# Sparse decode: each 1 MB gather of selected-branch rows made into four of 2 KB rows

## Chip, cores and metric

The kernel runs on 1 core of one Trainium2 chip. The metric is the device time of one execution in microseconds (us); lower is better.

## What is computed

One inference step of one layer of a hybrid decoder: a prompt of 256 tokens, and 8 decode sequences of 4 new tokens, each with 2048 cached rows. The layer mixes tokens in two ways, NSA (8 query heads, 2 key/value heads) and FoX (8 heads), merges them through gates, and ends in a convolutional feed-forward part. What the change touches is the selected-block branch of NSA for the decode sequences. Cut to what matters:

```
score   = where(forced, 1e6, where(avail, p_slc, -1))      # one score for each 64-row block
_, idx  = top_k(score, 16)
kg, vg  = kb[bi, gi, idx], vb[bi, gi, idx]                  # keys and values of the 16 blocks
lg      = einsum('bqgrd,bgqksd->bgrqks', q, kg) * scale - slope * dist
pr      = masked_softmax(lg, dist >= 0)
o       = einsum('bgrqn,bgqnd->bqgrd', pr, vg)
```

The cached rows `cache_sel_k` and `cache_sel_v` lie in pages of 128 rows, each row 2 x 64 floats (512 B). `page_table` says which pages belong to a sequence.

## The kernel before

The kernel is a row of stages (`c.stage()`, line 170 on). At the end of a stage every engine drains and all meet in a barrier (lines 183 and 186 of the profile); no engine starts the next stage before. Each engine has its own program, written out in order, and they meet through semaphores.

The stage of the change is `stage_nsa_decode` (line 1186 on). It handles the 8 sequences in two halves of four (`B4 = 4`, the index b). The kernel does not gather single blocks: it reads all 2048 cached rows of a sequence, partition p holding the 16 rows (`SLOTS`) from 16p on, and masks the blocks that are not selected with a large negative number in the logits (L1456). One gather on POOL's queue, an indirect DMA with one index for each partition, brings one sequence's keys or values: 128 rows of 8 KB, 1 MB, into a tile `stream_rows`. Tiles 0 to 3 hold the keys of a half, 4 to 7 the values. The index is in `eighth_row` (which eighth of a page). A second table of indices, `fox_row[:, k, :]` = 4 * eighth_row + k (L313), is there for FoX, whose rows are larger, so that its gathers take a quarter of the slots at a time.

The order on POOL around the change:

- at the end of `stage_compress`, when the last chunk has been turned (L921): `gather_sel_keys` for half 0, four gathers (L774). They are issued ahead of the stage's barrier, and POOL's part in the barrier stands behind them.
- in `stage_nsa_decode`: a wait for the constants `consts_select`, then four value gathers of half 0 (L1244);
- a wait until all keys of half 0 are turned (`kturn`, 20 signals), then four key gathers of half 1 (L774 by L1241);
- a wait for the third product of half 0 (`pv`), then four value gathers of half 1 (L1244) and eight gathers of `past_logf`, 128 rows of 512 B each (L1249);
- a wait until all keys of half 1 are turned, then the first four FoX gathers (L1180).

TensorE's order in a half: three small products with the new tokens and the compressed keys (L1296 to L1298), a gate sum (L1303), then five blocks of keys, the window's and four of the selected branch (four slots each). Of each block, 16 transposes (`turn`, L1284, four for each b, then one signal `kturn`), four copies from PSUM into `keys_turned` by DVE (L1365, b = 0 and 2) and ACT (L1376, b = 1 and 3), and four products with the queries (L1317); a block's transposes of b wait for the copy of b of the block before, since they share its bank. After that come the softmax (L1385 on ACT), the transposes of the probabilities (L1340) and the products with the values (L1353): first the window's, then the selected branch's, 17 tiles of four matmuls. DVE adds distances to logits (L1397), ranks the blocks (L1444 to L1453) and merges the branches (L1471 to L1477).

The two waits that the change alters, both on TensorE:

```
pe.wait_ge(k_in[b], 16 * (half + 1))                              # turn, L1276: keys of sequence b
pe.wait_ge(v_in if br == "sel" else wv_in, 64 * (half + 1))       # L1345: values, all four sequences
```

SyncE loads the window's keys and values (L1264) and the constants.

Of the kernel before, what the change touches and what calls it, by code (L numbers as in the profile page):

```python
# [29 lines left out]
KVW = NG * HD  # L30
# [9 lines left out]
SLOTS = 16  # L40
# [729 lines left out]

def gather_sel_keys(c, half, b):

    table = c.d["cache_sel_k"][0].rearrange("n (e s) g h -> (n e) (s g h)", s=SLOTS)
    c.nc.gpsimd.indirect_dma_start(c.stream[b][:, :], None, table,  # L774
                                   bass.IndirectOffsetOnAxis(ap=c.eighth_row[:, half * 4 + b:half * 4 + b + 1], axis=0)).then_inc(c.sel_k_in[b], 16)


class ChunkInputs:
# [405 lines left out]
def stage_nsa_decode(c):  # L1184
# [3 lines left out]
    nc, d = c.nc, c.d  # L1188
    B4 = 4
# [6 lines left out]
    with c.stage() as ctx:  # L1196
# [18 lines left out]
        load_select = c.constants("select", ctx, select_in)  # L1215
        far = c.sb("later_slots_distances", [P, (SLOTS - 4) * P], ctx=ctx)
        k_in = c.sel_k_in
        v_in, wk_in, wv_in = c.sem("sel_v_in"), c.sem("win_k_in"), c.sem("win_v_in")
        tail, kturn, kcopy = c.sem("nsa_tail_logits"), c.sem("nsa_keys_turned"), [c.sem(f"nsa_keys_copied_{e}") for e in "va"]
        qk, lcopy = c.sem("nsa_logits_ready"), c.sem("nsa_logits_copied")  # L1220
        shift, exps = {b: c.sem(f"nsa_{b}_max_ready") for b in W}, {b: c.sem(f"nsa_{b}_exp_ready") for b in W}
# [8 lines left out]
        def prob_fills():  # L1230

            return [("win", 0, 4, 0), ("win", 4, 1, 1), ("sel", 0, 4, 2), ("sel", 4, 4, 3), ("sel", 8, 4, 0), ("sel", 12, 4, 1), ("sel", 16, 1, 2)]

        @block.gpsimd
        def _(pool):
            pool.wait_ge(select_in, 16)
            for half in range(2):
                if half:
                    pool.wait_ge(kturn, B4 * U)
                    for b in range(B4):  # L1240
                        gather_sel_keys(c, 1, b)  # L1241
                    pool.wait_ge(pv, 3)
                for b in range(B4):
                    nc.gpsimd.indirect_dma_start(c.stream[B4 + b][:, :], None, d["cache_sel_v"][0].rearrange("n (e s) g h -> (n e) (s g h)", s=SLOTS),  # L1244
                                                 bass.IndirectOffsetOnAxis(ap=c.eighth_row[:, half * 4 + b:half * 4 + b + 1], axis=0)
                                                 ).then_inc(v_in, 16)

            for b in range(DB):
                nc.gpsimd.indirect_dma_start(c.past_logf[:, b].rearrange("p s h -> p (s h)"), None,  # L1249
                                             d["cache_fox_logf"][0].rearrange("n (e s) h -> (n e) (s h)", s=SLOTS),  # L1250
                                             bass.IndirectOffsetOnAxis(ap=c.eighth_row[:, b:b + 1], axis=0)).then_inc(c.past_logf_in, 16)
            pool.wait_ge(kturn, 2 * B4 * U)
            for n in range(B4):
                gather_fox_rows(c, n)
# [13 lines left out]
        def turn(pe, half, u):  # L1268

            br, k = units[u]  # L1270
            n = half * U + u
            for b in range(B4):
                if br == "win":
                    pe.wait_ge(wk_in, 64 * (half + 1))
                else:
                    pe.wait_ge(k_in[b], 16 * (half + 1))  # L1276
                if n:
                    pe.wait_ge(kcopy[b % 2], 2 * n - 1 + b // 2)
                if u == 0 and half:
                    pe.wait_ge(pcopy[0], 4)  # L1280
                    pe.wait_ge(pcopy[1], 3)
                for s in range(4):
                    src = wk[:, b, s, :] if br == "win" else kraw[b][:, 4 * k + s, :]
                    ins = nc.tensor.transpose(c.ps[b][:, s * P:(s + 1) * P], src, c.k("ident"))  # L1284
                ins.then_inc(kturn, 1)

        @block.tensor
        def _(pe):
            for half in range(2):

                if half:
                    pe.wait_ge(lcopy, U + 1)
                for b in range(B4):
                    q = c.qb[:, half * 4 + b, :]
                    rows = slice(32 * b, 32 * b + 32)
                    nc.tensor.matmul(c.ps[4][rows, 0:P], q, c.kT[:, 0, 2, :], start=True, stop=True)  # L1296
                    nc.tensor.matmul(c.ps[4][rows, P:2 * P], q, c.kT[:, 1, 2, :], start=True, stop=True)
                    ins = nc.tensor.matmul(c.ps[4][rows, 2 * P:3 * P], q, c.kcT[:, (half * 4 + b) * NCH:(half * 4 + b + 1) * NCH], start=True, stop=True)  # L1298
                ins.then_inc(tail, 1)

                if half:
                    pe.wait_ge(out_copy, 1)
                nc.tensor.matmul(c.ps[6][:, 2 * P:2 * P + 24], c.k("tokenrow")[:, half * P:(half + 1) * P],  # L1303
                                 c.kept[:, c.kept_at["ng"][0]:c.kept_at["ng"][0] + 24], start=True, stop=True).then_inc(gates_sum, 1)
                turn(pe, half, 0)
                for u in range(U):
                    n = half * U + u
                    if u + 1 < U:
                        turn(pe, half, u + 1)
                    pe.wait_ge(kcopy[0], 2 * (n + 1))  # L1310
                    pe.wait_ge(kcopy[1], 2 * (n + 1))
                    if u < 2:
                        pe.wait_ge(lcopy, half * (U + 1) + 1 if u == 1 else half * (U + 1))
                    else:
                        pe.wait_ge(lcopy, half * (U + 1) + u)
                    for b in range(B4):
                        ins = nc.tensor.matmul(c.ps[5 - u % 2][32 * b:32 * b + 32, :], c.qb[:, half * 4 + b, :], kT[n % 2][:, b, :], start=True, stop=True)  # L1317
                    ins.then_inc(qk, 1)
                    if u == 2:

                        pe.wait_ge(select_in, 16)
                        pe.wait_ge(cprob, half + 1)
                        nc.tensor.matmul(c.ps[6][:, 0:P], c.k("groupsum"), L["cmp"][:, :], start=True, stop=True).then_inc(score_sum, 1)
                        nc.tensor.transpose(c.ps[7][:, 3 * P:4 * P], L["cmp"][:, :], c.k("ident")).then_inc(cturn, 1)
                pe.wait_ge(ccopy, half + 1)
                if half:
                    pe.wait_ge(mrg, 3)
                for b in range(B4):
                    ins = nc.tensor.matmul(c.ps[7][32 * b:32 * b + 32, 0:P], pT["cmp"][:, 32 * b:32 * b + 32], c.vc[:, half * 4 + b, :], start=True, stop=True)
                ins.then_inc(pv, 1)  # L1330
                for f, (br, t0, n, bank) in enumerate(prob_fills()):
                    if t0 == 0:
                        pe.wait_ge(exps[br], half + 1)
                    if f >= 4:
                        e = f % 2
                        pe.wait_ge(pcopy[e], half * (4 - e) + (f - 4) // 2 + 1)
                    else:
                        pe.wait_ge(kcopy[bank % 2], 2 * U * (half + 1))
                    for s in range(n):
                        ins = nc.tensor.transpose(c.ps[bank][:, s * P:(s + 1) * P], L[br][:, (t0 + s) * P:(t0 + s + 1) * P], c.k("ident"))  # L1340
                    ins.then_inc(pturn, 1)
                for br, tiles, lo, done in (("win", 5, P, (1, 1)), ("sel", 17, 2 * P, (4, 3))):
                    pe.wait_ge(pcopy[0], half * 4 + done[0])
                    pe.wait_ge(pcopy[1], half * 3 + done[1])
                    pe.wait_ge(v_in if br == "sel" else wv_in, 64 * (half + 1))  # L1345
                    new = c.kept_at["sv" if br == "sel" else "wv"][0]
                    for s in range(tiles):
                        for b in range(B4):
                            if s == tiles - 1:
                                v = c.kept[:, new:new + KVW]  # L1350
                            else:
                                v = vraw[b][:, s, :] if br == "sel" else wv[:, b, s, :]
                            ins = nc.tensor.matmul(c.ps[7][32 * b:32 * b + 32, lo:lo + P], pT[br][:, s * P + 32 * b:s * P + 32 * b + 32], v,  # L1353
                                                   start=(s == 0), stop=(s == tiles - 1))
                    ins.then_inc(pv, 1)
                pe.wait_ge(out_ready, half + 1)
                nc.tensor.transpose(c.ps[6][:, P:2 * P], o[:, :], c.k("ident")).then_inc(out_turn, 1)
# [1066 lines left out]
```

## Time and profile before

| What | us |
|---|---|
| median of 3 runs | 1048.14 |
| lowest and highest of them | 1047.03, 1055.07 |
| the profiled execution | 1047.93 |
| its span in the trace | 1045.8 |
| TensorE busy with matmuls in it | 877.8 (84%) |
| VectorE (DVE), ScalarE (ACT), GpSimd (POOL) busy | 538.8, 355.5, 143.3 |

All positions below are us from the start of the span. PE is TensorE's matmul row and PEld its weight load, SP is SyncE; a q behind an engine's name is its sequencer, which runs waits and barriers. PEclk is the granted clock of TensorE as a share of full speed. A row of the timeline gives the start, the length, the engine, the line, the operation, the tile written and those read, how many instructions were merged in it, and in brackets how long the engine had been idle before it and what ended that.

### The profile page before, as it was taken

How to read it: one execution, taken by the hardware profiler on the slowest of the kernel's cores; microseconds unless marked ns; L12 is line 12 of the kernel's file. 1: busy time of each engine (PE TensorE's matmuls, PEld its weight loads, DVE VectorE, ACT ScalarE, POOL GpSimd, SP SyncE). 2: the span in 40 equal slices, each digit the busy share in tenths (PEclk: the TensorE clock that was granted, in tenths of full speed). 3: DMA queues.
4: the chain of work that ended last, by engine and by line, in shares of the span. 5: the costliest groups of instructions: out<-in, count | busy, mean ns of one | idle time of the engine just before them, and what ended most of it. 6: DMA issues, size and time to landing. Idle time of an engine off the chain costs nothing. (4 is left out here: it accounts for less than half of the span.)

```text
span 1045.8 us, 18213 instructions
## 1 busy us (share of the span) xinstructions
PE 877.8 (84%) x7327; PEld 725.6 (69%) x7327; DVE 538.8 (52%) x950; ACT 355.5 (34%) x605; POOL 143.3 (14%) x221
## 2 busy tenths in 40 slices
PE   2999358889999865556888887799997999999997
PEld 1888147879899754435666452399956898888885
DVE  5443658643424646475445240355555665665654
ACT  3231555442424222121233220244324434434431
POOL 0000300011120111412222432000000111111010
PEclk9899689999999976778999998899998999999999
DMA  5441583045422485546787999697514435535511
GB/s 194 133 147 55 168 226 117 2 133 138 154 82 82 162 311 199 206 161 256 293 322 282 396 425 416 203 241 217 160 68 161 160 122 164 197 120 177 184 40 54
DMA packets 95962, 191.68 MB, mean 183 GB/s; under 512 B 7418, under 2 KB 74778, under 8 KB 83514
## 3 DMA queue, kind: packets, MB, share of 16 engines
q1 hardware_dynamic: 80060, 87.45, 27.5%
q0 software_dynamic: 14544, 102.90, 25.4%
q8 instruction: 46, 0.75, 0.3%
q10 hardware_dynamic: 1296, 0.45, 0.2%
q14 instruction: 16, 0.13, 0.0%
HBM read 187.30 MB, written 7.64 MB: 186 GB/s over the span
## 5 line engine op out<-in xcount | busy, mean ns | idle before, releaser
L227 PE MATMUL banks<-tokens_turned_high,w_gates_high 128*128 128x288 f32 x320 | 96.0, 300 | 3.8 <-PEq L186 2.3
L229 PE MATMUL banks<-tokens_turned_high,w_gates_low 128*128 128x288 f32 x320 | 96.0, 300 | 0.0
L228 PE MATMUL banks<-tokens_turned_low,w_gates_high 128*128 128x288 f32 x320 | 94.6, 296 | 0.0
L958 PE MATMUL banks<-chunks_turned_high,cmp_w_high 64*128 64x256 f32 (+1 forms) x512 | 77.9, 296 | 5.3 <-DVE cmp_w_low L220 2.7
L1556 PE MATMUL banks<-consts_base,stream_rows 128*128 128x128 f32 x512 | 63.4, 287 | 14.9 <-DVE fox_keys_turned L1657 10.9
L958 PE MATMUL banks<-chunks_turned_low,cmp_w_high 64*128 64x256 f32 (+1 forms) x512 | 74.5, 283 | 0.0
L958 PE MATMUL banks<-chunks_turned_high,cmp_w_low 64*128 64x256 f32 (+1 forms) x512 | 74.2, 282 | 0.0
L1556 PEld LDWEIGHTS banks<-consts_base,stream_rows 128*128 128x128 f32 x512 | 60.3, 148 | 19.5 <-issue 18.5
L1669 ACT ACTIVATE fox_keys_turned<-banks 128x512 f32<-128x512 f32 x64 | 37.4, 597 | 96.5 <-PE banks L1633 58.6
L227 PEld LDWEIGHTS banks<-tokens_turned_high,w_gates_high 128*128 128x128 f32 x320 | 61.4, 192 | 4.8 <-issue 2.7
L220 DVE TENSOR_TENSOR chunks_turned_low<-banks,chunks_turned_high 128x512 fp32r<-128x512 f32 x64 | 41.1, 684 | 41.6 <-ACT chunks_turned_high L215 41.6
L228 PEld LDWEIGHTS banks<-tokens_turned_low,w_gates_high 128*128 128x128 f32 x320 | 62.1, 194 | 0.5
L229 PEld LDWEIGHTS banks<-tokens_turned_high,w_gates_low 128*128 128x128 f32 x320 | 61.1, 191 | 0.0
L958 PEld LDWEIGHTS banks<-chunks_turned_high,cmp_w_high 64*128 64x128 f32 x512 | 50.2, 188 | 12.8 <-issue 9.3
L215 ACT ACTIVATE chunks_turned_high<-banks 128x512 fp32r<-128x512 f32 x64 | 34.7, 595 | 71.2 <-PE banks L935 71.2
L227 PE MATMUL banks<-tokens_turned_high,w_up_gate_high 128*128 128x288 f32 x192 | 57.9, 302 | 0.0
L229 PE MATMUL banks<-tokens_turned_high,w_up_gate_low 128*128 128x288 f32 x192 | 56.9, 296 | 0.0
L228 PE MATMUL banks<-tokens_turned_low,w_up_gate_high 128*128 128x288 f32 x192 | 56.0, 292 | 0.0
L1589 PE MATMUL banks<-stream_rows,fox_probs_turned 128*32 128x512 f32 x256 | 44.3, 697 | 10.9 <-DMA stream_rows<-in_cache_fox_v,fox_row 10.6
L1657 DVE COPY fox_keys_turned<-banks 128x512 f32<-128x512 f32 x64 | 43.4, 689 | 15.1 <-PE banks L1556 14.6
L958 PEld LDWEIGHTS banks<-chunks_turned_high,cmp_w_low 64*128 64x128 f32 x512 | 50.3, 188 | 0.0
L958 PEld LDWEIGHTS banks<-chunks_turned_low,cmp_w_high 64*128 64x128 f32 x512 | 50.2, 188 | 0.0
(407 smaller groups left out, 2074.8 us busy)
## 6 DMA issues: line engine op xcount, KB each, us to landing
w_up_gate<-in_w_up SPq DMA_DIRECT2D x12, 1024.0 KB
w_up_gate<-in_w_gate SPq DMA_DIRECT2D x12, 1024.0 KB
w_down<-in_w_down SPq DMA_DIRECT2D x12, 1024.0 KB, 5.0
w_in_slot<-in_w_in SPq DMA_DIRECT2D x8, 1424.0 KB, 6.2
w_gates<-in_w_in SPq DMA_DIRECT2D x16, 512.0 KB, 5.6
w_out_rows<-in_w_out SPq DMA_DIRECT2D x8, 512.0 KB, 5.1
cmp_w<-in_cmp_w_k SPq DMA_DIRECT2D x4, 512.0 KB, 20.1
cmp_w<-in_cmp_w_v SPq DMA_DIRECT2D x4, 512.0 KB
```

The lines of the kernel that those rows point to most:

```text
L215: return nc.scalar.activation(high, x, ACT.Copy)
L220: return nc.vector.tensor_tensor(low, x, high.bitcast(F32), ALU.subtract)
L227: nc.tensor.matmul(out, lh, rh, start=start, stop=False, **kw)
L228: nc.tensor.matmul(out, lh, rl, start=False, stop=False, **kw)
L229: return nc.tensor.matmul(out, ll, rh, start=False, stop=stop, **kw)
L958: ins = nc.tensor.matmul(c.ps[4 + g][:, 0:w], x[rows, half * CS + 4 * q + i, :], y[k % 2][rows, i, src], start=(q + i + half + part == 0), ...
L1556: ins = nc.tensor.transpose(c.ps[j][:, s * P:(s + 1) * P], ring[r][:, s, j * P:(j + 1) * P], c.k("ident"))
L1589: ins = nc.tensor.matmul(c.ps[6 - half][32 * b:32 * b + 32, :], pT[:, s * P + 32 * b:s * P + 32 * b + 32], v, start=(s == SLOTS), stop=(s ...
L1657: copy(kT[b][:, j, :], c.ps[j][:, :]).then_inc(fcopy[e], 1)
L1669: copy = lambda a, b: nc.scalar.activation(a, b, ACT.Copy)
```

## The change

Each of the key and value gathers of this stage is split by slots into four: instead of one index for 16 slots (8 KB) there are four gathers with `fox_row`'s index for 4 slots (2 KB) each. The keys of a sequence still count on one semaphore, of which TensorE waits for all four quarters before the first transpose. The values are asked for quarter by quarter, all four sequences of a quarter together, with a semaphore for each quarter, and TensorE waits for quarter s // 4 ahead of the tiles that read it.

```diff
 def gather_sel_keys(c, half, b):
 
-    table = c.d["cache_sel_k"][0].rearrange("n (e s) g h -> (n e) (s g h)", s=SLOTS)
-    c.nc.gpsimd.indirect_dma_start(c.stream[b][:, :], None, table,
-                                   bass.IndirectOffsetOnAxis(ap=c.eighth_row[:, half * 4 + b:half * 4 + b + 1], axis=0)).then_inc(c.sel_k_in[b], 16)
+    table = c.d["cache_sel_k"][0].rearrange("n (r s) g h -> (n r) (s g h)", s=4)
+    for k in range(4):
+        c.nc.gpsimd.indirect_dma_start(c.stream[b][:, k * 4 * KVW:(k + 1) * 4 * KVW], None, table,
+                                       bass.IndirectOffsetOnAxis(ap=c.fox_row[:, k, half * 4 + b:half * 4 + b + 1], axis=0)).then_inc(c.sel_k_in[b], 16)
...
-        v_in, wk_in, wv_in = c.sem("sel_v_in"), c.sem("win_k_in"), c.sem("win_v_in")
+        v_in, wk_in, wv_in = [c.sem(f"sel_v_in{k}") for k in range(4)], c.sem("win_k_in"), c.sem("win_v_in")
...
-                for b in range(B4):
-                    nc.gpsimd.indirect_dma_start(c.stream[B4 + b][:, :], None, d["cache_sel_v"][0].rearrange("n (e s) g h -> (n e) (s g h)", s=SLOTS),
-                                                 bass.IndirectOffsetOnAxis(ap=c.eighth_row[:, half * 4 + b:half * 4 + b + 1], axis=0)
-                                                 ).then_inc(v_in, 16)
+                for k in range(4):
+                    for b in range(B4):
+                        nc.gpsimd.indirect_dma_start(c.stream[B4 + b][:, k * 4 * KVW:(k + 1) * 4 * KVW], None, d["cache_sel_v"][0].rearrange("n (r s) g h -> (n r) (s g h)", s=4),
+                                                     bass.IndirectOffsetOnAxis(ap=c.fox_row[:, k, half * 4 + b:half * 4 + b + 1], axis=0)
+                                                     ).then_inc(v_in[k], 16)
...
-                    pe.wait_ge(k_in[b], 16 * (half + 1))
+                    pe.wait_ge(k_in[b], 64 * half + 64)
...
-                    pe.wait_ge(v_in if br == "sel" else wv_in, 64 * (half + 1))
+                    if br == "win":
+                        pe.wait_ge(wv_in, 64 * (half + 1))
                     new = c.kept_at["sv" if br == "sel" else "wv"][0]
                     for s in range(tiles):
+                        if br == "sel" and s % 4 == 0 and s < SLOTS:
+                            pe.wait_ge(v_in[s // 4], 64 * (half + 1))
```

On POOL, from the end of the compress stage to the first FoX gathers, this stands in the program before (the branches and the ISA instruction are the barrier; in_cache_sel_k and in_cache_sel_v are the cached rows of the selected branch, and the last number of a row says how many follow each other):

```order
L774 DMA stream_rows<-in_cache_sel_k,eighth_row 128x2048 x4
L183 UNCONDITIONAL_BRANCH
L185 ISA
L1234 UNCONDITIONAL_BRANCH
L1244 DMA stream_rows<-in_cache_sel_v,eighth_row 128x2048 x4
L774 DMA stream_rows<-in_cache_sel_k,eighth_row 128x2048 x4
L1244 DMA stream_rows<-in_cache_sel_v,eighth_row 128x2048 x4
L1249 DMA past_logf<-in_cache_fox_logf,eighth_row 128x128 x8
L1180 DMA stream_rows<-in_cache_fox_k,fox_row 128x2048 x4
```

and this in the changed one, at the same place (lines behind the first hunk are one to five higher):

```order
L775 DMA stream_rows<-in_cache_sel_k,fox_row 128x512 x16
L183 UNCONDITIONAL_BRANCH
L185 ISA
L1235 UNCONDITIONAL_BRANCH
L1246 DMA stream_rows<-in_cache_sel_v,fox_row 128x512 x16
L775 DMA stream_rows<-in_cache_sel_k,fox_row 128x512 x16
L1246 DMA stream_rows<-in_cache_sel_v,fox_row 128x512 x16
L1251 DMA past_logf<-in_cache_fox_logf,eighth_row 128x128 x8
L1181 DMA stream_rows<-in_cache_fox_k,fox_row 128x2048 x4
```

Nothing changes places: each group of four has become sixteen, with a quarter of the columns, so POOL issues 64 gathers where it issued 16, the first 16 of them still ahead of the barrier. TensorE keeps its instructions and their order; its run of 64 matmuls on `stream_rows` at L1353 is cut by three more waits into four runs of 16.

## Rows read from the trace of the kernel before

**Rows 1.** The first line of the page.

```profile
span 1045.8 us, 18213 instructions
```

**Rows 2.** Timeline of POOL from 345 to 480: first, fourth or last gather of a train.

```profile
352.41 0.93 POOL L774 DMA_INDIRECT stream_rows<-in_cache_sel_k,eighth_row  x1 [36.79 <-PE banks L935]
...
356.14 0.94 POOL L774 DMA_INDIRECT stream_rows<-in_cache_sel_k,eighth_row  x1 [0.31 <-issue]
378.45 0.94 POOL L1244 DMA_INDIRECT stream_rows<-in_cache_sel_v,eighth_row  x1 [21.38 <-DMA consts_select<-in_consts_select]
...
382.18 0.94 POOL L1244 DMA_INDIRECT stream_rows<-in_cache_sel_v,eighth_row  x1 [0.30 <-issue]
393.00 1.83 POOL L774 DMA_INDIRECT stream_rows<-in_cache_sel_k,eighth_row  x1 [9.88 <-PE banks L1284]
...
418.69 0.94 POOL L1244 DMA_INDIRECT stream_rows<-in_cache_sel_v,eighth_row  x1 [20.14 <-PE banks L1353]
...
423.66 0.95 POOL L1249 DMA_INDIRECT past_logf<-in_cache_fox_logf,eighth_row  x1 [0.31 <-issue]
...
432.41 0.94 POOL L1249 DMA_INDIRECT past_logf<-in_cache_fox_logf,eighth_row  x1 [0.30 <-issue]
```

**Rows 3.** Stretches: length, busy PE, PEld, DVE, ACT, POOL, PEclk, DMA share, GB/s.

```profile
363.00:368.00 5.00, 0.00 (x0) 0.00 (x0) 0.06 (x1) 0.00 (x0) 0.00 (x0) 0.84 0.45 192
376.00:393.00 17.00, 14.96 (x111) 11.55 (x115) 12.28 (x26) 6.97 (x12) 3.76 (x5) 0.88 0.96 373
422.00:436.00 14.00, 5.29 (x30) 3.94 (x30) 2.86 (x7) 0.98 (x2) 8.61 (x10) 0.71 0.77 310
434.00:436.00 2.00, 0.72 (x4) 0.32 (x2) 0.33 (x1) 0.39 (x1) 0.00 (x0) 0.50 0.12 33
```

**Rows 4.** Barrier instructions of L183, 355 to 372: ns min/median/max, first and last start.

```profile
L183 POOLq DRAIN  x1: 14973/14973/14973, 352.2 to 352.2; - x1
...
L183 DVEq DRAIN  x1: 10/10/10, 363.3 to 363.3; - x1
```

**Rows 5.** The same view of L183 from 450 to 480, the stage's end.

```profile
L183 POOLq DRAIN  x1: 17035/17035/17035, 448.5 to 448.5; - x1
```

**Rows 6.** Timeline from 355.9 to 362: matmul L1021 and its reader L1158, twice.

```profile
356.00 1.12 PE L1021 MATMUL banks<-prompt_cmp_v_by_head,prompt_cmp_probs_turned 128*128 128x512 f32 x2
...
358.24 0.69 DVE L1158 TENSOR_TENSOR h_rows<-banks,h_rows 128x512 f32<-128x512 f32 x1 [1.05 <-PE banks L1021]
...
360.37 1.13 PE L1021 MATMUL banks<-prompt_cmp_v_by_head,prompt_cmp_probs_turned 128*128 128x512 f32 x2
...
361.53 0.69 DVE L1158 TENSOR_TENSOR h_rows<-banks,h_rows 128x512 f32<-128x512 f32 x1 [1.23 <-PE banks L1021]
```

**Rows 7.** Timelines of PE and DVE from 376 to 394, half 0.

```profile
376.17 3.67 PE L1284 MATMUL banks<-consts_base,win_k_rows 128*128 128x128 f32 x16 [4.81 <-DMA win_k_rows<-in_state_win_k]
...
381.69 1.07 PE L1317 MATMUL banks<-keys_turned,nsa_q_decode 128*32 128x512 f32 x8
...
384.16 0.75 DVE L1397 SCALAR_TENSOR_TENSOR win_logits<-consts_nsa,banks 128x512 f32<-128x512 f32 x1 [0.30 <-PE banks L1317]
...
392.65 1.06 PE L1317 MATMUL banks<-keys_turned,nsa_q_decode 128*32 128x512 f32 x8
```

**Rows 8.** Timeline from 420 to 450, half 1.

```profile
422.09 1.95 PE L1284 MATMUL banks<-consts_base,win_k_rows 128*128 128x128 f32 x16
...
427.15 0.69 DVE L1365 COPY keys_turned<-banks 128x512 f32<-128x512 f32 x1 [1.66 <-remote]
...
435.61 0.60 ACT L1376 ACTIVATE keys_turned<-banks 128x512 f32<-128x512 f32 x1 [5.74 <-PE banks L1284]
...
448.38 1.06 PE L1317 MATMUL banks<-keys_turned,nsa_q_decode 128*32 128x512 f32 x8
```

**Rows 9.** Timeline of PE from 410 to 420: the products with the selected branch's values.

```profile
414.49 3.67 PE L1353 MATMUL banks<-stream_rows,sel_probs_turned 128*32 128x128 f32 x128
```

**Rows 10.** All gathers into stream_rows, from their issue to landing.

```profile
DMA to landing us min/median/max: 5.5/8.2/14.9
```

## The prediction

> **What bounds the kernel now.** I read the page's head first: a span of 1045.8 us [rows 1]. The profiled execution took 1047.93 us, so 2.1 us lie outside the span; the median of the runs shown is 1048.14 us, 0.2 above it. The change touches only the gathers of the NSA decode, so the view that counts is the timeline of POOL, which issues them [rows 2]. Then I read who waits in that stage: the table of stretches [rows 3], the sequencers' barrier instructions [rows 4, 5], and the timelines of the two halves [rows 6 to 9].
>
> The reader is to see four things. (1) A gather occupies POOL for 0.94 us and the next begins 1.24 us after it: the fourth key gather begins at 356.14, the first at 352.41. (2) Neither keys nor values are waited for. The values of half 0 are asked for from 378.45 to 382.18 [rows 2] and first read at 414.49 [rows 9]; a gather of 1 MB lands 5.5 to 14.9 us after it is issued [rows 10]. The wait that the change cuts in four is over before it begins. (3) The barrier ahead of the stage is ended by POOL. DVE's drain is done at 363.3, but POOL's DRAIN runs from 352.2 for 14.97 us, to 367.17 [rows 4], and from 363 to 368 TensorE has no work at all [rows 3]. POOL's drain ends 11.0 us after its last gather began; at the next barrier 448.5 + 17.04 = 465.5, far behind that stage's last gather too [rows 5]. So it waits for the gathers to land, and the last of them decides. (4) In a train of gathers issued back to back, TensorE's signals come late from about the fourth on. The copy at L1158 needs the matmul L1021: it starts at 358.24, 1.12 us after that matmul's row ends (356.00 + 1.12), with POOL's train just over; at 361.53, no gather being issued, it starts 0.03 us after [rows 6]. The same in half 0: L1317 ends at 382.76, its reader starts at 384.16, 1.4 us later [rows 7], while the fourth value gather is on POOL. In half 1 four value gathers and eight of past_logf make a train of twelve, 418.69 to 433.35 [rows 2]. There the 16 transposes of the window keys end at 424.04, but their four copies start from 427.15 to 435.61 [rows 8]. TensorE is busy 5.29 of 14 us between 422 and 436 [rows 3]. (TensorE's ends are modelled; the starts of the copies are not.)
>
> The price of a train can be read off by comparing the halves, which run the same instructions. From the first transpose to the last L1317 it is 376.17 to 392.65 = 16.5 us in half 0 beside a train of four [rows 7], and 422.09 to 448.38 = 26.3 us in half 1 beside a train of twelve [rows 8]. Eight more gathers: 9.8 us, 1.22 each, about one issue. This price lies on the path: the key block at L1284 waits for the copies of the block before, and the copies for TensorE's signals.
>
> **The change part by part.** Work taken away: none. Each of 16 gathers becomes 4 with 128 rows of 2 KB, so 48 gathers are added, in four places: key half 0, value half 0, key half 1, value half 1, 12 each. A gather's time on POOL does not depend on the row: past_logf, with 512 B rows, also takes 0.95 us [rows 2]. So each place costs POOL 12 × 1.244 = 14.9 us more. The bytes stay the same.
>
> *Key half 0.* The last gather begins at 352.41 + 15 × 1.244 = 371.1 instead of 356.1, and the barrier hangs on its landing. Before, that took 11.0 us to the drain's end because 4 MB were asked for in 4 us; now 256 KB come every 1.24 us (206 GB/s, where 373 were moved between 376 and 393 [rows 3]), so the queue is never deep. I take the least landing time, 5.5 us for 1 MB: the drain ends at about 376.5, 9 us later. Bounds: 7 (landing in 3 us) to 12 (8.2 us, the median). The end of the compress stage on TensorE gets slower beside this train, but has 13 us of cover then. **+9.**
>
> The Trainium skill, in "DMA: Bandwidth & Descriptors", section "Anatomy of one DMA", gives a DMA from GpSimd about 2.0 us plus its bytes over 436 GB/s; by that 256 KB would land after an estimated 2.6 us and this term would be +7.
>
> *Value half 0.* The train of 16 starts as soon as consts_select is in (378.45 before) and lies beside the turning of the keys. At 1.22 us for each of 12 added gathers the price is 14.7 us. But the train must not be longer than the work it slows: slowed work makes some progress. In half 1, four copies of turned keys began in the 13.5 us up to 435.61 [rows 8]; half 0 does all its 20 in 16.5 us, which is 16 in that time, so a quarter of the usual pace is left. I take 12. Bounds: 0 (if it is the depth of the queue that blocks, see the rivals) to 14.7. **+12.**
>
> *Key half 1.* POOL waits here for the last turn of half 0 as before (393.00), and is free in time: its value train ends 18.7 us after 378.45, and the turn comes 12 us later than before. Beside it now lie the ranking of the blocks, the softmax and the turning of the probabilities, mostly DVE and ACT work; TensorE gives some ten signals in it, of which the last logits and the five fills of turned probabilities are on the path. Two late by 1 us each: **+2.** Bounds 0 to 7.
>
> *Value half 1.* After the third signal of half 0's products (418.69 before), 16 value gathers and the 8 of past_logf: a train of 24, 29.9 us, beside the turning of half 1, which needed 26.3 already. 12 added gathers again: 14.7 by the price, 12 by the same argument. Bounds: −11 (the block gone) to 14.7. **+12.** Keys gathered from 393.00 are long there, since the half begins 26 us after, and the sixteenth starts 18.7 us after the first. Behind this train on POOL stand only the first FoX gathers, which wait for the end of the turning anyway.
>
> *The waits.* TensorE's four waits on values instead of one are met: the last quarter of half 0 is asked for at 397.1 + 9 and read after 414.5 + 21. Keys wait for all quarters. Cost and gain nothing.
>
> Sum: 9 + 12 + 2 + 12 = 35 us; 1047.9 + 35 = 1082.9, **1083 us**, and against the median the same within 0.2.
>
> **The rivals.**
> R1, *only the barrier*: 2 KB rows leave the DMA queue shallow, and the late signals do not multiply with the number of gathers. For it: the late signals of half 1 begin when 4 MB are queued. Against it: the last late copy of half 1 begins at 435.61, when the DMA engines are busy for 0.12 of the time [rows 3]; and beside the train of four the signals are in time again at 361.53, while the gathers' data land until shortly before the drain's end at 367.17 [rows 4, 6]. It gives +9 and up to 3 more: 1057 us.
> R2, *the other side*: the depth of the queue is the cause. Then half 1 gets back what it takes longer than half 0, 9.8 us, both halves get back the 1.4 us that half 0 loses, and the barrier costs 9: 1047.9 + 9 − 9.8 − 2.8 = 1044.3, no slower than before. It decides if the copies of half 1's window keys start within 3 us of the transposes.
> R3, *issuing is free*: the Trainium skill says in "DMA: Bandwidth & Descriptors", section "Issuing engines are not separate DMA queues", that the sequencer's time to initiate a DMA is usually small against the DMA itself. As a mechanism here: the gathers of key half 0 overlap the compress stage, the drain does not wait for the last. 1048 us. Here the row speaks against it: 1.24 us of issue stand against 256 KB, which at the 373 GB/s of [rows 3] take 0.7 us, and the drain has already been seen to end the barrier.
>
> **How the numbers follow.** The forecast (1068 to 1096: terms at 7 + 8 + 0 + 5 and 12 + 14.7 + 7 + 14.7) has 0.60; between it and R1, a part of the blocking, 0.08; R1 0.18; R2 0.08; R3 0.06. The range leaves R2, R3 and a part of R1 out: 1055 to 1096. A measurement of this kernel tells about 1% from no change, 10.5 us. Faster by more than that only if R2 is larger than I think: 0.04. Within 1% (up to 1058.6): R3, most of R2, two thirds of R1: 0.24. Slower: 0.72.
>
> **What would show it.** POOL: 64 gathers of 0.94 us at the sel lines, 16 in a row at 1.24 us. Barrier: POOL's drain ends near 376, the first transposes near 385. Half 0 from first transpose to last L1317: 28 us instead of 16.5; half 1: 38 instead of 26.3. No idle time of TensorE ended by a landing of sel rows. I am wrong if the turning phases keep their lengths (R1) or half 1's shortens to 16 us (R2), or if the barrier stays at 367 (R3).

## The result, and the profile of the changed kernel

The changed kernel takes 1093.11 us (median of 10 runs, 1087.86 to 1100.18) against 1050.59 us before (10 runs). The ratio is 1.0422, 95% interval 1.0385 to 1.0458: slower by 42.5 us. The forecast was 1083, range 1055 to 1096, slower.

The page's head and the timeline of POOL, first and last gather of the first two trains, against [rows 1, 2]:

```profile
span 1096.8 us, 18261 instructions
...
PE 898.3 (82%) x7327; PEld 738.4 (67%) x7327; DVE 539.5 (49%) x950; ACT 355.7 (32%) x605; POOL 190.8 (17%) x269
```

```profile
357.75 0.95 POOL L775 DMA_INDIRECT stream_rows<-in_cache_sel_k,fox_row  x1 [38.29 <-PE banks L936]
...
376.54 0.95 POOL L775 DMA_INDIRECT stream_rows<-in_cache_sel_k,fox_row  x1 [0.30 <-issue]
397.59 0.95 POOL L1246 DMA_INDIRECT stream_rows<-in_cache_sel_v,fox_row  x1 [20.10 <-DMA consts_select<-in_consts_select]
...
416.53 0.94 POOL L1246 DMA_INDIRECT stream_rows<-in_cache_sel_v,fox_row  x1 [0.30 <-issue]
```

Sixteen gathers in 18.8 us, 1.25 us apart, 0.95 us each: a quarter of the row costs POOL what the whole row did, as forecast.

The barrier ahead of the stage, in the view of L183 between 355 and 390 (ns min/median/max, first and last start), against [rows 4]:

```profile
L183 POOLq DRAIN  x1: 18522/18522/18522, 362.5 to 362.5; - x1
...
L183 PEldq DRAIN  x1: 2810/2810/2810, 382.4 to 382.4; - x1
...
L183 DVEq DRAIN  x1: 10/10/10, 385.9 to 385.9; - x1
```

The barrier comes 28.1 us after the first key gather (385.9 - 357.75); before it was 14.8 (367.17 - 352.41, [rows 2, 4]). But POOL does not end it: its drain is over at 381.0. TensorE's is over at 385.2, DVE's behind it. What TensorE does there is in the stretches of its matmuls at L959 alone (length, busy PE and PEld with counts, clock, DMA share, GB/s):

```profile
358.00:364.00 6.00, 4.61 (x67) 4.22 (x68) 1.00 0.52 158
364.00:380.00 16.00, 6.17 (x24) 3.24 (x23) 0.64 0.64 203
```

From about 364 on, a good 1 us after the fifth gather begins (362.77), 24 matmuls of that line start in 16 us, where 67 started in the 6 us before. They stand in groups of 24 with no wait and no signal inside; so it is not only TensorE's signals that are late: TensorE itself is held up. The profile puts its idle time down to "issue", nothing that it shows. A load of instructions is not seen either: in the view of the DMA queues from 357 to 388 stand the gathers' queue and SyncE's, and neither of the two instruction queues of the profile's page.

```profile
q0 software_dynamic: 1280, 4.20, 43.3%
q1 hardware_dynamic: 16, 0.06, 1.2%
```

The timeline of TensorE in the two turning phases, against [rows 7, 8]:

```profile
394.84 3.67 PE L1286 MATMUL banks<-consts_base,win_k_rows 128*128 128x128 f32 x16 [6.16 <-DMA win_k_rows<-in_state_win_k]
...
408.24 0.63 PE L1286 MATMUL banks<-consts_base,stream_rows 128*128 128x128 f32 x4 [3.75 <-issue]
409.71 1.09 PE L1286 MATMUL banks<-consts_base,stream_rows 128*128 128x128 f32 x4 [0.84 <-issue]
412.61 1.09 PE L1286 MATMUL banks<-consts_base,stream_rows 128*128 128x128 f32 x4 [1.81 <-DVE keys_turned L1370]
417.44 1.09 PE L1286 MATMUL banks<-consts_base,stream_rows 128*128 128x128 f32 x4 [3.75 <-issue]
...
421.75 3.65 PE L1286 MATMUL banks<-consts_base,stream_rows 128*128 128x128 f32 x16 [0.41 <-DVE keys_turned L1370]
425.33 1.56 PE L1319 MATMUL banks<-keys_turned,nsa_q_decode 128*32 128x512 f32 x8
...
456.89 1.94 PE L1286 MATMUL banks<-consts_base,win_k_rows 128*128 128x128 f32 x16
...
496.90 1.06 PE L1319 MATMUL banks<-keys_turned,nsa_q_decode 128*32 128x512 f32 x8
```

"Turning" is the time from the first transpose of the window keys to the start of the products (L1319) that are issued right behind the last block's transposes. They are the fourth of the five groups of products of a half, and the last row shown here for each half. The prediction takes them for the last, "last L1317". The fifth group starts 6.3 us later before the change (398.99 and 454.72), and 5.3 and 6.3 us later in the changed kernel (430.64 and 503.24). The turning lasts 425.33 - 394.84 = 30.5 us in half 0 (16.5 before) and 496.90 - 456.89 = 40.0 in half 1 (26.3). While the value train runs, one block of 16 transposes takes from 408 to 418.5. Part of the price is the clock, which falls when TensorE stands still: it is granted 0.50 of full speed from 410 to 420, where TensorE is busy for 4.44 of 10 us, and still from 420 to 426, with no DMA left there, so the 16 transposes at 421.75 take 3.65 us and not 1.94:

```profile
410.00:420.00 10.00, 4.44 (x20) 2.03 (x18) 0.69 (x1) 0.60 (x1) 5.68 (x6) 0.50 0.64 204
420.00:426.00 6.00, 5.58 (x27) 4.08 (x27) 5.64 (x10) 2.25 (x5) 0.33 (x1) 0.50 0.00 0
```

In all: the barrier 13.4 us later after the first gather, half 0's turning 14.0 longer, the way from there to half 1's first transposes 31.6 instead of 29.4, half 1's turning 13.7 longer: 43.2 us, and 42.5 were measured. The profiled executions lie further apart (1099.16 and 1047.93); of these 51.2 us, 3.8 had gathered at 211 us, where the kernels are the same, and 1.5 more by the first key gather; the last 2.7 lie behind the turning of half 1.

### The profile page after: what moved, and what is told of

Its sections match the earlier page's. It is cut to its first block and busy times, and to the rows that moved or that the text cites. A ratio compares the mean times of both kernels' runs of the same rounds, so it can differ in the third digit from the quotient of the medians.

```text
span 1096.8 us, 18261 instructions
## 1 busy us (share of the span) xinstructions
PE 898.3 (82%) x7327; PEld 738.4 (67%) x7327; DVE 539.5 (49%) x950; ACT 355.7 (32%) x605; POOL 190.8 (17%) x269
## 3 DMA queue, kind: packets, MB, share of 16 engines
q1 hardware_dynamic: 80060, 87.45, 26.3%
## 5 line engine op out<-in xcount | busy, mean ns | idle before, releaser
L959 PE MATMUL banks<-chunks_turned_high,cmp_w_high 64*128 64x256 f32 (+1 forms) x512 | 79.7, 300 | 10.6 <-issue 5.1
L959 PE MATMUL banks<-chunks_turned_high,cmp_w_low 64*128 64x256 f32 (+1 forms) x512 | 76.0, 287 | 3.1 <-issue 3.0
L959 PE MATMUL banks<-chunks_turned_low,cmp_w_high 64*128 64x256 f32 (+1 forms) x512 | 76.4, 288 | 1.9 <-issue 1.9
L959 PEld LDWEIGHTS banks<-chunks_turned_high,cmp_w_high 64*128 64x128 f32 x512 | 50.9, 191 | 17.2 <-issue 13.8
L220 DVE TENSOR_TENSOR chunks_turned_low<-banks,chunks_turned_high 128x512 fp32r<-128x512 f32 x64 | 41.1, 684 | 41.6 <-ACT chunks_turned_high L215 41.6
L959 PEld LDWEIGHTS banks<-chunks_turned_high,cmp_w_low 64*128 64x128 f32 x512 | 51.2, 191 | 4.5 <-issue 4.5
L959 PEld LDWEIGHTS banks<-chunks_turned_low,cmp_w_high 64*128 64x128 f32 x512 | 51.1, 192 | 4.5 <-issue 4.5
L2273 POOL COPY conv_new_state<-up_turned 128x2 f32 (+1 forms) x24 | 16.7, 695 | 199.8 <-ACT up_turned L2242 199.8
```

The costliest lines, as they stand in the source:

```text
L220: return nc.vector.tensor_tensor(low, x, high.bitcast(F32), ALU.subtract)
L959: ins = nc.tensor.matmul(c.ps[4 + g][:, 0:w], x[rows, half * CS + 4 * q + i, :], y[k % 2][rows, i, src], start=(q + i + half + part == 0), ...
L2273: nc.gpsimd.tensor_copy(dst[:, :, 0:2], ue[f][:, SEQ:SEQ + 2].unsqueeze(1))
```

## The experiments

Twelve kernels ran, each timed against the kernel before on the same chip, each with a profile. "Turning" is the phase defined above.

**1 and 2: one half of the change each.** e1 takes from the change only the values' gathers and waits, e2 only the keys'.

> Only the values are gathered in quarters; the keys keep their 1 MB gathers. Theory T (while a train of gathers is being issued back to back, from about the fourth on, TensorE is held up by about 1.15 us for each further gather, wherever it stands): the two turning phases stay long as in the changed kernel (half 0 about 30 us against 16.5, half 1 about 40 against 26.3), the compress stage keeps its length of before; 27 to 29 us slower than before, so about 1078. Rival P (the price is made by key and value gathers together, or once for all at the barrier and what comes after it): less than 20 us slower.

> Only the keys are gathered in quarters, the values keep their 1 MB gathers. Theory T: the compress stage ends about 13 us later, the middle of the decode stage costs about 2 us, both turning phases keep 16.5 and 26.3 us; 15 us slower than before, about 1065. Rival P: 20 us or more slower. Rival B of the recorded prediction for this place (the barrier alone, through POOL's drain, 7 to 12 us, TensorE being done by then): 9 us, and TensorE's drain well before POOL's; against it already stands that in the changed kernel TensorE's plain matmuls at L959 stretch out to 381 us.

e1: 1077.0 us, ratio 1.0258 (1.0216 to 1.0299); turnings 32.1 and 41.1 us. e2: 1066.65 us, 1.0180 (1.0133 to 1.0226); turnings 16.6 and 26.8. So 27.9 and 17.6 us, together 45.5, with 42.5 for both at once: the parts add up within the intervals. Theory T had 27 to 29 and 15. In e2 the barrier's rows of L183 read like the changed kernel's, and settle what ends it:

```profile
L183 POOLq DRAIN  x1: 18942/18942/18942, 358.2 to 358.2; - x1
...
L183 PEldq DRAIN  x1: 2538/2538/2538, 378.9 to 378.9; - x1
```

POOL is drained at 377.1, TensorE at 381.4, and DVE's drain follows at 382.2.

**3 and 4: the kernel before, its eight small gathers moved.** This changes neither the bytes nor the count, only what stands beside them.

In e3:

```diff
                     for b in range(B4):
                         gather_sel_keys(c, 1, b)
+                    for b in range(DB):
+                        nc.gpsimd.indirect_dma_start(c.past_logf[:, b].rearrange("p s h -> p (s h)"), None,
...
                     pool.wait_ge(pv, 3)
```

In e4 the same eight stand behind the four value gathers of half 0.

> The kernel before, with past_logf's eight gathers put behind the key gathers of half 1, ahead of the wait for the third product: the train of twelve beside half 1's turning becomes one of four, and one of four behind the turning of half 0 becomes one of twelve, beside softmax and ranking. Theory T: half 1's turning falls from 26.3 to 17 us, the middle pays at most 2 us: 7 to 9 us faster than before, about 1042. Rival D (the depth of the queue or the megabytes of the values hold TensorE up, not the number of gathers): within 2 us of before, since the four 1 MB gathers stay where they are and only 0.5 MB of small ones move.

> The kernel before, with past_logf's eight gathers put behind the value gathers of half 0: the train of twelve stands beside half 0's turning, and one of four beside half 1's. Theory T: the price moves with it: half 0's turning 24 to 26 us instead of 16.5, half 1's 17 instead of 26.3; in all within 2 us of before. Rival H (half 1 is slow for a reason of its own: four megabytes of FoX or window rows, its late keys, its copies): half 1 stays at 26 us, half 0 pays or doesn't; 0 to 10 us slower.

e3: 1039.77 us, ratio 0.9911 (0.9879 to 0.9943), faster than before; half 1's turning 16.8 us instead of 26.3:

```profile
427.04 1.95 PE L1284 MATMUL banks<-consts_base,win_k_rows 128*128 128x128 f32 x16
...
443.81 1.06 PE L1317 MATMUL banks<-keys_turned,nsa_q_decode 128*32 128x512 f32 x8
```

The train of twelve beside softmax and ranking costs nothing there: from the end of half 0's turning to half 1's first transposes it is 28.3 us, 29.4 before. e4: 1049.51 us, 1.0008 (0.9982 to 1.0033); turnings 26.8 and 16.8, the price has moved to the other half with the train. This excludes the queue's depth and the megabytes (rival R2 of the prediction), since 512 B rows do it, and a weakness of half 1.

**5 and 6: transfers without gathers, and POOL busy without gathers.**

In e5, on SyncE's queue, with the value gathers on POOL taken out:

```diff
+                        sp.dma_start(c.stream[B4 + b][:, k * 4 * KVW:(k + 1) * 4 * KVW],
+                                     d["cache_sel_v"][0].rearrange("n (r s) g h -> (n r) (s g h)", s=4)[lo:lo + P, :]).then_inc(v_in[k], 16)
```

In e6, behind half 0's value gathers:

```diff
+                if half == 0:
+                    for _i in range(12):
+                        link(nc.gpsimd.memset(c.past_logf[:, :].rearrange("p b s h -> p (b s h)"), 0.0))
```

> The values come in the same quarters (16 loads of 128 rows of 2 KB in each half, with the same four waits), but as plain loads on SyncE's queue from fixed rows of the cache: the page table is left out for the values. POOL issues no value gathers at all, past_logf's eight are all that stands on POOL beside half 1's turning. Theory T (what holds TensorE up is gathers being issued by POOL, not the transfers): half 0's turning about 16 us against 30 in the kernel with quartered values; half 1's between 17 and 22, for its train is eight, five of them past the third; 1040 to 1049 us. Rival D (the transfers of 2 KB rows hold TensorE up): about 30 and 27 us or more, 1065 to 1078.

> The kernel before, with twelve memsets of past_logf (128x1024, 0.95 us each by the row of such a memset) on POOL behind the value gathers of half 0, where the changed kernel has twelve more gathers. Theory T (gathers being issued): half 0's turning stays at 16.5 us, the time within 3 us of before. Rival B (POOL busy with anything, for instance with writes to SBUF, holds TensorE or its readers up): half 0's turning 25 us or more, 10 us or more slower.

e5: 1037.17 us, ratio 0.9867 (0.9825 to 0.9908); turnings 16.1 and 12.9 us. As many quarters with the same waits, from another queue and without indices, hold nothing up, though the DMA engines are busy for all of half 0's turning (389 GB/s from 378 to 395). One thing in its expectation was off: with the values gone from POOL the wait for the third product went too, and past_logf was gathered beside softmax, so half 1 had no train at all. That makes 12.9 us the length of an undisturbed turning in half 1.

e6: 1051.88 us, 1.0029 (1.0008 to 1.0051): 2.8 us slower, within the 3 that theory T allowed, but half 0's turning is 21.0 us, between the two theories. Where the 4.5 us come from begins in the view of one DVE instruction, first e6, then before:

```profile
L1437 DVE TENSOR_SCALAR later_slots_distances<-consts_select x3: 419/1245/1251, 389.8 to 391.3; 128x512 f32<-128x512 f32 x3
```

```profile
L1433 DVE TENSOR_SCALAR later_slots_distances<-consts_select x3: 418/418/420, 384.8 to 385.5; 128x512 f32<-128x512 f32 x3
```

Two of three instructions take 1.25 us beside POOL's memsets and not 0.42, and the keys' copies queue behind them. TensorE waits for the copies, its clock is granted 0.50 from 394 to 398, and what follows runs slower:

```profile
394.19 3.65 PE L1288 MATMUL banks<-consts_base,stream_rows 128*128 128x128 f32 x16 [3.11 <-DVE keys_turned L1369]
397.77 1.94 PE L1321 MATMUL banks<-keys_turned,nsa_q_decode 128*32 128x512 f32 x8
```

Before, this block starts 2.9 us after the products ahead of it and not 4.2, its transposes take 1.94 us and its products 1.07. So 1.2 us are the wait, 2.6 the lower clock, and 0.6 were lost ahead of the memsets. TensorE is delayed through a reader, as rival B allows for, at about half the length that rival B gave it; inside a group of matmuls it is not held up. The Trainium skill, in "SBUF — State Buffer", section "SBUF: two separate sides", has it that VectorE and GpSimd share a pair of ports that one instruction holds to its end; these rows agree. It also says that TensorE never waits for another engine there. No run here shows whether TensorE's hold-up beside gathers has to do with these ports at all; by that rule alone the changed kernel would have kept its turnings.

**7 and 11: the train of twelve with pauses.** Five memsets of 128x128 behind each gather (e7), or one (e11).

```diff
                                             bass.IndirectOffsetOnAxis(ap=c.eighth_row[:, b:b + 1], axis=0)).then_inc(c.past_logf_in, 16)
+                for _i in range(5):
+                    link(nc.gpsimd.memset(idle[:, :], 0.0))
```

> The kernel before, with five memsets of 128x128 (some 0.2 us each) on POOL behind each of the twelve gathers beside half 1's turning, so that a gather comes about every 2.5 us instead of every 1.24. Theory T1 (TensorE is held up only while gathers stand back to back): half 1's turning falls to 17 to 20 us, 6 to 9 us faster than before. Theory T2 (each gather has its price of 1.2 us whatever the gap): half 1's turning stays at 24 to 27 us and the time within 2 us of before.

> As the kernel with five memsets behind each of the twelve gathers beside half 1's turning, but with one: a gather every 1.5 us instead of every 2.5 (and 1.24 without any). Theory T1a (it is a share of POOL's time: TensorE progresses in the gaps): half 1's turning is shortened in part, 17 to 23 us. Theory T1b (any pause between two gathers lets TensorE's signals out): 13 to 14 us, like five memsets, about 1039. Theory T1c (a queue of gathers has to drain, which a short pause does not do): 24 us or more, about 1047.

e7: 1039.07 us, ratio 0.9908 (0.9873 to 0.9943). POOL is busy for 10.4 of the 13 us from 423 to 436, a gather every 2.5 us, and TensorE is not held up (its clock is at 1.00 there):

```profile
419.83 0.93 POOL L1246 DMA_INDIRECT stream_rows<-in_cache_sel_v,eighth_row  x1 [18.97 <-PE banks L1360]
420.75 1.28 POOL L1251 MEMSET idle_rows<- 128x128 f32 x5
422.30 0.94 POOL L1246 DMA_INDIRECT stream_rows<-in_cache_sel_v,eighth_row  x1 [0.27 <-POOL idle_rows L1251]
```

```profile
423.24 1.94 PE L1291 MATMUL banks<-consts_base,win_k_rows 128*128 128x128 f32 x16
...
436.26 1.06 PE L1324 MATMUL banks<-keys_turned,nsa_q_decode 128*32 128x512 f32 x8
```

13.0 us, as in e5. Spaced out, the train lasts to 448, so only five of its twelve gathers start within the turning; at 1.2 us each they would still cost 6 us, and the turning is as long as without any. So it is not the number of gathers but that they stand back to back (T1, not T2). It began with the fourth in my reading of the trace before; against 13.0 even the train of four costs 3.8 us (16.8 in e3), though only its last gather starts within the turning (427.38, the first transposes 427.04): the hold-up outlasts the issue. e11: 1044.07 us, 0.9945 (0.9917 to 0.9972); a gather every 1.44 us, with 0.5 us between two and not 0.3, leaves a turning of 18.8 us. A pause of 0.2 us more already gives back 7.5 of the 13.3 (T1a).

**8: the key gathers behind the barrier**, on top of e3.

```diff
-            pool.wait_ge(turned, NSTEP)
-            for b in range(4):
-                gather_sel_keys(c, 0, b)
...
+            for b in range(B4):
+                gather_sel_keys(c, 0, b)
             pool.wait_ge(select_in, 16)
```

> past_logf ahead of the wait for the third product, as in the faster kernel of the first group (1039.8), and half 0's four key gathers moved behind the barrier. If POOL's drain, which waits for the gathers to land, sets the barrier: it falls from 3.9 us behind DVE's drain to less than 1 us behind it, and up to 3.9 us could be won, about 1036. Rival (the 4 MB now land beside the constants and the window keys, for which TensorE waits): what the barrier gives is taken back, 1038 to 1044.

1044.18 us, ratio 0.9953 (0.9931 to 0.9976), so 4.4 us slower than e3: the rival was right. The barrier is won, DVE's drain (366.3) now ends it. What is late next is the window's keys, for which TensorE waits 13.3 us after its small products (5.7 in e3). Counted from DVE's drain, the first transposes come 16.1 us after it, 13.1 in e3, which is 3.0 of the 4.4 us:

```profile
382.37 3.68 PE L1283 MATMUL banks<-consts_base,win_k_rows 128*128 128x128 f32 x16 [13.29 <-DMA win_k_rows<-in_state_win_k]
```

**9: quartered values, spaced.** e1 with three memsets behind each value gather, one every 2.0 us.

> The kernel with values in quarters and whole keys (1077.0 us in the first group; turnings of 32.1 and 41.1 us), with three memsets of 128x128 on POOL behind each value gather: a gather every 2.0 us. Theory T1 (TensorE is held up only while gathers stand back to back, as the run with the spaced train of half 1 has it, 13.0 us against 26.3): the turnings come back to 16 and 13 us, and the kernel to about 1077 - 16 - 28 = 1033; up to 6 more if the keys of half 1, whose gathers stand behind 32 us of value gathers, come late: 1033 to 1042. Rival S (small rows cost by themselves, or the gap of 2.0 us is too short): over 1050.

1056.08 us, ratio 1.0068 (1.0037 to 1.0100): the number is rival S's (over 1050), but its reason is not. The turnings did come back, to 16.6 and 13.2 us (e1: 32.1 and 41.1), so small rows cost nothing by themselves and 2.0 us is gap enough. But the spaced value train of half 1 now lasts to 461, and past_logf and the first FoX gathers, not spaced, stand behind it beside the products with the values. The timeline of TensorE there:

```profile
466.85 0.39 PE L1361 MATMUL banks<-stream_rows,sel_probs_turned 128*32 128x128 f32 x7
467.57 0.45 PE L1361 MATMUL banks<-stream_rows,sel_probs_turned 128*32 128x128 f32 x5 [0.32 <-issue]
469.00 0.43 PE L1361 MATMUL banks<-stream_rows,sel_probs_turned 128*32 128x128 f32 x4 [0.99 <-issue]
...
478.91 5.12 PE L1361 MATMUL banks<-stream_rows,sel_probs_turned 128*32 128x128 f32 x92 [1.03 <-issue]
```

The 64 matmuls of these tiles, two records each, took 3.67 us in a row before [rows 9]. Here they go through a few at a time, with a pause of about 1 us between, from 466.85 to 479, while the train lasts (its last gather begins at 475.77); then 92 run together. TensorE's waits name no landing there, only "issue", and the kernel has a wait on values only ahead of every 32nd record. This is the plainest sight of the mechanism: plain matmuls, nothing to wait for. They take 17 us instead of 3.7 (the last of it at the lower clock), and POOL's drain, 461.8 + 26.6 = 488.4, ends the next barrier 0.6 us behind DVE's (486.8 + 1.0). That is 14 of the 14 to 23 us by which the kernel is slower than T1's 1033 to 1042; the products of half 0 lose 3 more beside the four key gathers of half 1 (420.45 to 427.4, 3.7 us before). What is left was not followed up.

**10: both cures together.** e3 with five memsets behind each value gather of both halves.

> past_logf ahead of the wait for the third product (1039.8 alone), and five memsets of 128x128 behind each value gather of both halves. By theory T1 the late signals that a train of four still leaves go too: half 0's turning 16.1 instead of 16.7 us, half 1's 13.0 instead of 16.8; 1035 to 1037. Rival (the train of four costs nothing that another wait doesn't cost again): 1039 to 1041.

1036.53 us, ratio 0.9893 (0.9859 to 0.9927): 12.4 us faster than before, and 5% faster than the changed kernel. Turnings 16.3 and 13.0 us.

**12: half 0's quartered keys, spaced.** e2 with three memsets behind each of its first sixteen gathers.

> The kernel with only the keys in quarters (1066.7 us; there TensorE's drain ends at 381.4 us and POOL's at 377.1), with three memsets of 128x128 on POOL behind each of half 0's sixteen key gathers, one every 2.0 us. Theory T1 (a gap lets TensorE go on; POOL's drain waits for the last landing): TensorE is done with the compress stage at about 363 to 366 again, and now POOL's drain alone ends the barrier: 352.4 + 15 x 2.0 + 5.5 = 388, 21 us later than before; with the 2 us of half 1's keys about 1072. Rival (TensorE's plain matmuls of that stage, which signal nothing, were stretched by the transfers): TensorE's drain stays near 380, the rest as above.

1070.95 us, ratio 1.0217 (1.0195 to 1.0240). TensorE's drain is over at 367.9 us, and POOL ends the barrier alone, 34.1 us after its first gather at 358.04:

```profile
L183 PEldq DRAIN  x1: 1187/1187/1187, 366.7 to 366.7; - x1
...
L183 DVEq DRAIN  x1: 10/10/10, 368.7 to 368.7; - x1
...
L183 POOLq DRAIN  x1: 2580/2580/2580, 389.5 to 389.5; - x1
```

So both prices of quartered keys are real, and a pause only trades one for the other: back to back they hold TensorE up, spaced they keep the barrier waiting.

The price of a train, from all runs (turning in us):

| gathers in the train at the turning, back to back | half 0 | half 1 |
|---|---|---|
| none (e5; half 1 of e7 and e10 spaced) | 16.1 | 12.9, 13.0, 13.0 |
| 4 (before; e3, e4) | 16.5 | 16.8, 16.8 |
| 12 (e4; before) | 26.8 | 26.3 |
| 16 (changed, e1) | 30.5, 32.1 | |
| 24 (changed, e1) | | 40.0, 41.1 |

In half 1 that is (40.0 - 13.0) / 24 = 1.13 us for each gather.

## Why the prediction was right, and where it was off

*Where the time would go* was right: all of the 42.5 us is in the four places named, and the two of the values and the two of the keys can be switched on apart (e1, e2). That a gather costs POOL the same whatever its row, that keys and values are never waited for, and that the quarter waits gain nothing, the profile after shows: among TensorE's waits in this stage the only landing is that of win_k_rows.

*Value half 0*, forecast 12 (0 to 14.7), came out at 14.0; *value half 1*, 12, at 13.7; *key half 1*, 2, at 2.1. (With the fifth group of products as the end of half 0's turning, value half 0 is 13.0 and key half 1 is 3.1; the sum is the same.) The step that fell short is the argument that slowed work makes a quarter of its usual pace. The low ends 8 and 5 of these terms in the range's sum follow from no bound named. The whole price by the row comparison, 12 x 1.22 = 14.7, was the better guide, and the table has 1.13 a gather.

*Key half 0*, forecast 9 (7 to 12), came out at 13.4, outside its bounds, and here the reason was wrong. The argument on POOL's drain holds for POOL: it ends 23.3 us after the first gather instead of 14.8, 8.5 later. What failed is the sentence that the end of the compress stage on TensorE "has 13 us of cover". Its work there was held up until 4 us after POOL was done. I had read the mechanism as late signals, and counted on matmuls without signals going through; 24 of them in 16 us say otherwise, and so do the rows of e9. For POOL's own part I took 5.5 us from the last gather's start to the drain's end; it is 4.5 (376.54 to 381.0, and 387.60 to 392.1 in e12), and for the last 1.5 of them the DMA engines are at rest (from 379.5 on, and from 390.6 in e12). The estimate by the Trainium skill's "DMA: Bandwidth & Descriptors" ("Anatomy of one DMA"), 2.6 us for a landing, stands against these 3.0 us to the end of the transfers; as a price for the barrier it lacks the drain.

*Two readings of the rows* were off, and neither moved the sum. The "last L1317" is the last but one, as said above. And the 1.4 us by which half 0's reader was to start late (382.76 to 384.16) are not a late signal: DVE was busy with its own work until 383.86, as its timeline has it, and its row in [rows 7] names 0.30 us of idle time.

```profile
383.57 0.29 DVE L1422 SCALAR_TENSOR_TENSOR cmp_logits<-cmp_logits 128x128 f32<-128x128 f32 x1
```

So beside trains of four the prediction's rows show a late signal at L1158 [rows 6], and not in half 0's turning.

*The rivals.* R1, only the barrier, is out: the turnings grew by 14.0 and 13.7. R2, the queue's depth, is out: 0.5 MB of small gathers move the price about (e3, e4). R3, issuing is free, is out by the added gathers' 14 us in each turning and by e5: as many loads from SyncE cost nothing, from POOL 28 us.

What stays open is where TensorE is held. The runs show that it takes gathers issued back to back, that neither their bytes, nor as many transfers from another queue, nor a busy POOL do it, and that a pause of 1.3 us undoes it and one of 0.2 us in part. What the gathers and TensorE share was not found.

## What to carry to other kernels

Do not split a gather on POOL for its own sake. In these runs it costs a gather's full time again, about 1.25 us whatever the row, and while gathers stand back to back TensorE hardly moves, even in plain matmuls. Count the gathers that stand in a row and look what TensorE does beside them: put the train beside softmax or other work of DVE and ACT, break it up with a little other work of POOL, or load by another queue. Before an engine barrier count the landing and the drain too, 4.5 us here from the start of the last gather, since POOL's drain waits for it.

## What was not expected of the hardware

That TensorE's plain matmuls are held up by gathers, not only its signals (24 in 16 us at L959). That 0.2 us more between gathers already gives back more than half of the price (18.8 us against 26.3 and 13.0). That memsets on POOL stretch a 0.42 us DVE instruction to 1.25 us, yet leave TensorE alone when they stand between gathers.
